# A fused two-layer block in fp32: stage order, waits and one early load rearranged in the first block

## The diff under test

Seven edits, none of which changes the arithmetic: (1) the loads of `decay` and `rgain` move from behind the third chunk of weights to ahead of the small gains; (2) ScalarE does the second quarter of S_V after `Ln` and not between `Exp` and `Ln`, and VectorE does it after `sb_logs(0)` and not before; (3) TensorE does S_V's quarter 2 after the second scores; (4) GpSimd's rotary no longer waits for `sb_logs(0)`; (5) VectorE sums three tiles of modulation ahead of the retention output, where it summed one, and two behind it; (6) Silu of the gate comes later on ScalarE, w_out's quarters 2 and 3 earlier on both engines; (7) around x1, the first two quarters of `wq` are split one step earlier, and the halves of `h_round(3)` come together behind all quarters.

```diff
@@ SyncE
+            sp.dma_start(spare[:, :], a["decay"]).then_inc(ld_early, 16)
+            sp.dma_start(rgain, a["ret_gain"].partition_broadcast(P)).then_inc(ld_early, 16)
             for k, name in enumerate(("sb_q", "sb_k", "sb_out", "g_q")):
                 sp.dma_start(small[:, k, :], a[name].partition_broadcast(P)).then_inc(ld_early, 16)
...
-            weights(RING)
-            sp.dma_start(spare[:, :], a["decay"]).then_inc(ld_decay, 16)
-            sp.dma_start(rgain, a["ret_gain"].partition_broadcast(P)).then_inc(ld_decay, 16)
-            weights(RING + 1)
...
-            for n in range(RING + 2, NTH["wq", RING]):
+            for n in range(RING, NTH["wq", RING]):
                 weights(n)
@@ TensorE
             log_stays(0)
-            token_parts("win", S_V, [2])
             pe.wait_ge(S["sb_logw"], 1)
             head_scores(4, 1).then_inc(S["sb_z"], 1)
-            token_parts("win", S_V, [3])
+            token_parts("win", S_V, [2, 3])
@@ ScalarE
-            log_break(0, beside=[1])
-            split("win", S_V, parts=[2, 3])
+            log_break(0)
+            split("win", S_V, parts=[1, 2, 3])
...
             h_round(2, only=0)
-            act.wait_ge(emptied_by["act"], emptied_count("win", R_G))
-            act.activation(proj[:, :, 3 * HW:4 * HW], proj[:, :, 3 * HW:4 * HW], ACT.Silu).then_inc(S["ret_gate"], 1)
+            split("wout", 0, parts=[2])
             act.wait_ge(S["y_centered"], 1)
             act.activation(tiles[:, 2, 0:1024].rearrange("p (b n) -> p b n", b=NB), proj[:, :, 0:HW], ACT.Square)\
                 .then_inc(S["squared"], 1)
-            split("wout", 0, parts=[2])
+            split("wout", 0, parts=[3])
+            act.wait_ge(emptied_by["act"], emptied_count("win", R_G))
+            act.activation(proj[:, :, 3 * HW:4 * HW], proj[:, :, 3 * HW:4 * HW], ACT.Silu).then_inc(S["ret_gate"], 1)
             root(16, 4, 6, "var_s", 4, "std_s")
-            split("wout", 0, parts=[3])
@@ GpSimd
             pool.wait_ge(emptied_by["act"], emptied_count("win", R_K))
-            pool.wait_ge(S["sb_ls"], 1)
@@ VectorE
-            dve.wait_ge(ld_early, 80)
+            dve.wait_ge(ld_early, 112)
...
             sum_pages(2)
-            split("win", S_V, parts=[1])
             sb_logs(0)
-            split("win", S_V, parts=[2, 3])
+            split("win", S_V, parts=[1, 2, 3])
             sb_weights(0)
...
-            dve.wait_ge(ld_decay, 32)
...
             split("wout", 0, parts=[1])
-            sum_pages(1)
+            sum_pages(3)
+            own(take_columns(M_GATE1, M_GATE1 + KC, len(FIRST_TILES) + 3 * KC))
+            dve.sem_inc(S["gate_cols"], 1)
             dve.wait_ge(S["ret_y_out"], 2)
...
             h_round(2, only=0)
             dve.tensor_tensor(yr, yr, over_heads(4), ALU.subtract).then_inc(S["y_centered"], 1)
-            sum_pages(1)
+            split("wout", 0, parts=[2])
             head_squares(4, 2, 4)
-            sum_pages(1)
-            own(take_columns(M_GATE1, M_GATE1 + KC, len(FIRST_TILES) + 3 * KC))
-            dve.sem_inc(S["gate_cols"], 1)
-            split("wout", 0, parts=[2])
+            split("wout", 0, parts=[3])
...
-            split("wout", 0, parts=[3])
             split("wout", 1, parts=[0, 1])
...
                 if b == 0:
                     dve.wait_ge(S["out_done"], 1)
                 else:
+                    split("wq", 0, parts=[0])
                     stands(dve, "wout", 1)
...
                 if b == 1:
                     dve.wait_ge(S["x1_ready"], 2)
                     dve.sem_inc(emptied_by["dve"], 2)
-                    split("wq", 0, parts=[0])
+                    split("wq", 0, parts=[1])
...
-            split("wq", 0, parts=[1])
-            h_round(3, gain=column(modc, M_SCALE2), shift=column(modc, M_SHIFT2), only=0)
             split("wq", 0, parts=[2, 3])
-            h_round(3, gain=column(modc, M_SCALE2), shift=column(modc, M_SHIFT2), only=1)
+            h_round(3, gain=column(modc, M_SCALE2), shift=column(modc, M_SHIFT2))
```

More of the change, by code:

```diff
@@ L359, in two_blocks @@
         uT = arena[:, 4096:6144].rearrange("p (s f t) -> p s f t", s=2, f=4)
-        ld_ident, ld_const, ld_x, ld_pos, ld_c, ld_gain, ld_early, ld_decay, ld_keys, ld_late, ld_cmp = (
-            sem(s) for s in ("ld_ident", "ld_const", "ld_x", "ld_pos", "ld_c", "ld_gain", "ld_early", "ld_decay", "ld_keys",
+        ld_ident, ld_const, ld_x, ld_pos, ld_c, ld_gain, ld_early, ld_keys, ld_late, ld_cmp = (
+            sem(s) for s in ("ld_ident", "ld_const", "ld_x", "ld_pos", "ld_c", "ld_gain", "ld_early", "ld_keys",
                              "ld_late", "ld_cmp"))
@@ L1222, in fill_gates, with log_break @@
                                   zeros[:, :].unsqueeze(1).to_broadcast([P, n // (P * ZEROS), ZEROS])).then_inc(gates_zeroed, 16)
-            def log_break(b4, beside=()):
+            def log_break(b4):
                 t = tiles[:, 2 * b4, :]
@@ L1229, in log_break @@
                 own(act.activation(t, t, ACT.Exp, scale=-1.0))
-                if beside:
-                    split("win", S_V, parts=beside)
                 act.activation(t, t, ACT.Ln, bias=1.0).then_inc(S["sb_L"], 1)
```

## What the kernel has to compute

```python
# modulation from c: silu(c) @ ada_w + ada_b -> shift1, scale1, gate1, shift2, scale2, gate2
h = rms_norm(x, norm1_gain) * (1.0 + scale1) + shift1
# h @ w_in (1024 x 3584): R_Q R_K R_V R_G (retention), S_Q S_K S_V (stick breaking), 512 columns each
y_ret = head_group_norm(retention(rotary(q), rotary(k), v)) * silu(g)      # decay table per head
z = q . k / sqrt(d)                                                        # stick_breaking
log_beta = log_sigmoid(z); log_stay = where(mask, log_beta - z, 0)
w = where(mask, exp(log_beta + reverse_cumsum(log_stay) - log_stay), 0);  y_sb = w @ v
x = x + gate1 * (concat([y_ret, y_sb]) @ w_out)
h2 = rms_norm(x, norm2_gain) * (1.0 + scale2) + shift2
x = x + gate2 * peer(h2)                                                   # then a second block
```

## Where the time went without the edit

| | before |
|---|---|
| median of 3 runs | 1362.45 us (1361.98 to 1363.16) |
| the profiled execution | 1361.98 us, span 1360.2 us |
| TensorE matmul busy | 1293.6 us, 95% |
| VectorE busy | 980.5 us, 72% |
| ScalarE busy | 674.0 us, 50% |
| GpSimd busy | 303.6 us, 22% |
| 116 to 128 us | TensorE busy 8.50 of 12 us, granted clock 0.72 |
| 196 to 206 us | TensorE busy 8.19 of 10 us, granted clock 0.55 |

### One profiled run, no edit

The page is one execution under the profiler, slowest core; times in us unless marked ns, Lnnn a source line. Parts: engine busy times, 40 slices in busy tenths (PEclk is TensorE's granted clock), DMA queues, the critical chain, the costliest instruction groups (busy, mean ns, idle before and its releaser), DMA issues.

```text
span 1360.2 us, 20027 instructions
## 1 busy us (share of the span) xinstructions
PE 1293.6 (95%) x8046; PEld 1151.8 (85%) x8046; DVE 980.5 (72%) x1904; ACT 674.0 (50%) x890; POOL 303.6 (22%) x186
## 2 busy tenths in 40 slices
PE   3798989999999999999999999999989998899998
PEld 3676779999999999999888888888867787799997
DVE  6988877899999799644676677667767355655554
ACT  2664544555555544444544544555445553554443
POOL 0135100188876867640000000000000040000000
PEclk8898989999999999999999999999989997999999
DMA  9964549877777778879897887878545341355552
GB/s 366 350 240 169 213 170 325 309 218 233 233 233 239 232 212 247 307 232 321 319 305 273 288 289 268 298 276 305 216 165 175 112 165 62 125 186 189 187 191 84
DMA packets 138288, 317.12 MB, mean 233 GB/s; under 512 B 24784, under 2 KB 71121, under 8 KB 132307
## 3 DMA queue, kind: packets, MB, share of 16 engines
q1 hardware_dynamic: 101106, 265.42, 54.8%
q10 hardware_dynamic: 14016, 33.56, 6.6%
q0 software_dynamic: 23072, 16.86, 6.5%
HBM read 280.61 MB, written 35.20 MB: 232 GB/s over the span
## 4 chain that ended last, share of the span: by engine, by line
PE 84%; DVE 12%; ACT 2%; issue 1%; DMA 1%; DVEq 0%; SPq 0%; ACTq 0%
PE ps L627 11%; PE ps L629 11%; PE ps L628 11%; PE ps L616 10%; PE ps L615 10%; PE ps L617 10%; PE ps L593 3%; PE ps L594 3%; PE ps L595 3%; DVE w_lo L1633 2%; DVE peer_arena L2044 2%; DVE peer_arena L2043 2%; PE ps L957 1%; DVE arena L1713 1%; PE ps L976 1%
## 5 line engine op out<-in xcount | busy, mean ns | idle before, releaser
L1633 DVE TENSOR_TENSOR w_lo<-wring,w_hi 128x1024 fp32r<-128x1024 f32 (+1 forms) x404 | 493.3, 1226 | 219.5 <-ACT w_hi L1168 215.8
L1168 ACT CAST w_hi<-wring 128x1024 fp32r<-128x1024 f32 (+1 forms) x404 | 420.0, 1045 | 317.7 <-PE ps L617 212.9
L615 PE MATMUL ps<-hT_hi,w_hi 128*128 128x256 f32 x1344 | 377.0, 281 | 0.1
L616 PE MATMUL ps<-hT_lo,w_hi 128*128 128x256 f32 x1344 | 376.0, 280 | 0.0
L617 PE MATMUL ps<-hT_hi,w_lo 128*128 128x256 f32 x1344 | 375.2, 279 | 0.0
L1585 POOL DMA_INDIRECT gates_of_second<-late x128 | 246.7, 1927 | 137.2 <-DMA gates_of_second<-zeros 56.1
L615 PEld LDWEIGHTS ps<-hT_hi,w_hi 128*128 128x128 f32 x1344 | 252.5, 188 | 0.6 <-DVE w_lo L1633 0.2
L616 PEld LDWEIGHTS ps<-hT_lo,w_hi 128*128 128x128 f32 x1344 | 252.3, 188 | 0.3
L627 PE MATMUL ps<-w_hi,a_hi 128*128 128x512 f32 x640 | 252.0, 394 | 0.0
L617 PEld LDWEIGHTS ps<-hT_hi,w_lo 128*128 128x128 f32 x1344 | 251.6, 187 | 0.0
L629 PE MATMUL ps<-w_hi,a_lo 128*128 128x512 f32 x640 | 250.6, 392 | 0.0
(11 more groups left out here) (313 smaller groups left out, 1420.9 us busy)
## 6 DMA issues: line engine op xcount, KB each, us to landing
wring<-in_peer_down SPq DMA_DIRECT2D x32, 2048.0 KB, 8.2
wring<-in_peer_up SPq DMA_DIRECT2D x32, 2048.0 KB, 7.9
wring<-in_w_in SPq DMA_DIRECT2D x12, 2048.0 KB, 8.9
pages<-in_ada_t POOLq DMA_DIRECT2D x32, 512.0 KB, 5.0
acts_by_expert<-pages ACTq DMA_DIRECT2D x32, 512.0 KB, 3.3
peer_arena<-acts_by_expert SPq DMA_DIRECT2D x32, 512.0 KB, 8.7
wring<-in_w_up SPq DMA_DIRECT2D x8, 2048.0 KB, 8.7
wring<-in_w_down SPq DMA_DIRECT2D x8, 2048.0 KB, 7.9
```

What stands on the lines that cost most here:

```text
L615: pe.matmul(o, hi[:, k, :], hT_hi[:, k, :], start=(k == 0), stop=False)
L616: pe.matmul(o, hi[:, k, :], hT_lo[:, k, :], start=False, stop=False)
L1168: act.copy(split_part(kind, w_hi, u, width(kind, j)), part_of(kind, wring[:, n % RING, :], u, width(kind, j))).then_inc(split_hi, 1)
L1633: dve.tensor_tensor(lo, part_of(kind, wring[:, n % RING, :], u, width(kind, j)), hi, ALU.subtract)\
```

## Expected

TensorE, 95% busy, was taken to carry the end, idling only where the ScalarE and VectorE chain is late. Terms 2 + 1.5 + 2.4 + 0.7, about +6.5 us, less 1 us for slack, gave 1368.0 us, range 1361.5 to 1373.0.

## Measured

Change in run time: +0.9%.

The changed kernel takes 1373.81 us, median of 16 runs (1364.04 to 1376.38), against 1360.95 us for the kernel before (16 runs, 1356.69 to 1363.16): a ratio of 1.009, interval 1.0075 to 1.0104, so 10 to 14 us slower, about 12.2 us by the ratio. The profiled execution took 1368.99 us with a span of 1367.0 us.

The account below looks back on a forecast made before the run.

Parts of the forecast that it names:

- Four places where TensorE is kept waiting: Third weight chunk, S_V's second quarter, hT_lo and the second block's gating: 2 + 1.5 + 2.4 + 0.7, about +6.5 us.
- the load order: Decay and gain delay the third weight chunk about 3 us; first scores' copy +2 us, 1 us off for VectorE's slack.
- the log stage: Stick breaking: TensorE waits for S_V's second quarter and the log weights, part returns before second cumulative sums; net +1.5 us.
- The clock: Shorter wait before the second cumulative sums keeps granted clock up; with first term absorbed, some 3 us back, about 1359 us.
- The sums ahead of the reduce: Two more tile sums and gate columns before a reduce with 0.18 us of slack delay hT_lo, which releases TensorE: +2.4 us.
- The quarter of wq ahead of the second gating: On VectorE, idle 0.85 us there; the quarter's high part arrives late in that gap: +0.7 us.

## Afterwards

### Why the prediction had the direction and not the size

About +5.5 us was forecast, 1368.0 us with a range to 1373.0; measured were +12.2 us and a median of 1373.81 us. Four places where TensorE is kept waiting were named, and a longer wait stands at each of them. The size failed: first in the load order, sized at 2 us less 1 us of slack where it measured 5.0 us, and then in the lower clock behind added waits, which was priced at nothing.

**The main cause.** The slowdown comes from three delays on the chain through ScalarE and VectorE that feeds TensorE in the first 210 us, carried to an end that a 95% busy TensorE sets. The largest by the ratios is the order of the loads (decay and gain ahead of the small gains, and with these ahead of the third chunk of weights): alone it makes the kernel 5.0 us slower (ratio 1.0037, interval 1.0023 to 1.005), and the change without it is 7.8 us slower instead of 12.2. The edits from the retention output on give 3.7 us alone (1.0027, 1.0012 to 1.0042), which the interval does not separate from the loads, and the log stage 1.0 us (1.0007, 0.9989 to 1.0025), which it does not separate from nothing. Together 9.7 us; the other 2.5 us are within the intervals of these four ratios and were not resolved. The clock is a candidate for them that no run isolates: the mean granted clock was 0.970 over 34 executions of the changed kernel and over the 6 of the change with the loads put back, against 0.974 for the kernel before and 0.973 to 0.975 for each part alone. Among the executions of the changed kernel themselves 0.001 of granted clock goes with about 1 us.

**The loads were sized at +2 us, less 1 us for slack; they cost 5.0.** The step was that 1.25 MB at about 400 GB/s delay the third weight chunk by 3 us, and VectorE's slack takes up part. Both halves of it failed. With decay and gain alone moved ahead, the chunk was 4.7 us late (59.95 against 55.27 us), and in the whole change 5.6 us (60.84 us). The rate was one error: 407 GB/s from 44 to 48 us, with decay and gain alone moved ahead, is what all queues moved. GpSimd's modulation tiles took 0.57 MB of these 1.63 MB, and the loads of SyncE about 265 GB/s; at that rate 1.25 MB take 4.9 us, an estimate. In the whole change, where the small loads of the compression stand ahead of the chunk too, its issue also slipped from 43.75 to 46.98 us. The slack was the other error, and no smaller: none was there. VectorE's program has the reciprocal, the normalization and the next quarter behind the quarter of that chunk, so it stood idle for it:

```profile
61.91 1.23 DVE L1627 TENSOR_TENSOR w_lo<-wring,w_hi 128x1024 fp32r<-128x1024 f32 x1 [6.47 <-ACT w_hi L1165]
```

It ran without a gap from there to the copy, in either kernel, so it had no idle time with which to catch up: the copy that the first scores need was 5.5 us late (81.15 against 75.61 us) for a chunk 5.6 us late. TensorE waited 1.0 us for it before the first scores, and 2.2 us at 63.29 us for the weights of the late chunk themselves, which the forecast did not name. An engine's program without gaps hands on a delay whole. The forecast had read the same density as a partial buffer. The small loads of the compression ahead of the chunk, on their own, changed nothing that the runs resolve (ratio 0.9994, interval 0.9979 to 1.0009).

The Trainium skill, "DMA: Bandwidth & Descriptors", Queues, rings and completion order, says that each DMA engine consumes its descriptors in ring order. The trace agrees: with decay and gain put ahead in the same queue, the chunk behind them came 4.7 us late.

**The log stage was sized at +1.5 us; alone it measured +1.0 us (-1.5 to 3.4),** and its trace came 2.6 us late to the expert-up stage. The steps up to TensorE held: it waited 3.9 us for S_V's second quarter and 1.8 us for the log weights, and the 6.2 us that it used to wait before the second cumulative sums disappeared. But those waits add up to less than before, and by waits alone nothing would be lost. What stayed behind goes with the clock: from 80 to 135 us the granted clock was 0.88 where it had been 0.94, though executions of kernels with equal code up to there differ by 0.03. So the term came near the measured size in part by luck. In the changed kernel the mask beside GpSimd's rotary took 2.37 us where it had taken 1.29, and three quarters of weights 2.2 us each, where one away from the rotary takes 1.22 us.

The Trainium skill, "SBUF — State Buffer", Who interferes with whom, says that a VectorE instruction with two SBUF inputs contends with a GpSimd instruction that reads SBUF, and one with at most one SBUF input outside the 2-port modes does not. The trace agrees: the quarters and the mask, with both inputs in SBUF, lengthened, and the instruction of the second logs that takes one input from PSUM (ps) kept its 1.75 us beside the rotary:

```profile
122.21 1.75 DVE L1780 SCALAR_TENSOR_TENSOR arena<-ps,arena 128x1536 f32<-128x1536 f32 x1
```

**The sums ahead of the reduce were sized at +2.4 us.** The step was that two more sums of modulation and the gate columns stand ahead of a reduce with 0.18 us of slack, and so ahead of hT_lo, which releases TensorE. Its wait for hT_lo went from 2.6 to 5.0 us, with these sums alone as with the whole change: exact as a wait. The effect on the end was not resolved for the sums by themselves (+1.2 us, interval -1.1 to 3.4).

**The quarter of wq ahead of the second gating was sized at +0.7 us.** The wait for the diagonal of the second block of tokens, which stands behind that gating, went from 3.0 to 3.8 us. The sums, this quarter and the moved Silu together cost 3.7 us alone (1.6 to 5.7), against 3.1 us in the forecast.

**The clock was named only as a way to a faster kernel.** Here it cost. The waits of TensorE up to 250 us grew by 6.9 us (43.4 to 50.3), but the expert-up stage, behind all changed code, began 10.8 us late (659.2 against 648.4 us). The other 3.9 us are, by subtraction, mostly products at the lower clock; they are 5.7 us if the 1.8 us of wait are left out that only stand where transposes ran faster than before. Behind a new wait of 2.2 us they started 0.43 us apart for about 3 us (1.2 GHz) before they were 0.23 us apart (2.4 GHz), and behind a new wait of 3.9 us again. With the order of the loads alone changed, waits grew by 3.0 us and the expert-up stage came 7.0 us late; the granted clock was 0.52 from 85 to 90 us, where the kernel before has 1.00. A wait added to TensorE has to be priced with the slow products that can stand behind it.

### What to carry to other kernels

A large load moved ahead in a full queue delays what stands behind it, by its bytes over the rate that this queue gets and not the rate of all queues together. A consumer that runs without gaps passes the delay on whole: here no idle time stood behind the delayed step to take it up. Look for slack at the exact instruction that releases TensorE; 0.18 us of slack ahead of a reduce turned two moved sums into 2.4 us of waiting. When several small reorderings are made together, time each alone: here one was within the noise of the timed runs (+1.0 us), and the largest was a change of load order for data first read at 140.82 us in the kernel before, some 85 us after the chunk that it held up (55.27 us). Then time them together, since the parts need not add up (9.7 us of 12.2).

### What the runs showed beyond that

The second half of the program, untouched by the change, differed between profiled executions by as much as single edits do. From the first product of the expert-up stage to the last product of its line it took 705.1 us before (648.4 to 1353.5), 706.4 us with the order of the loads alone changed (655.4 to 1361.8), and 700.8 us with decay and gain alone moved ahead (652.2 to 1353.0). The granted clock from 1100 to 1150 us was 0.80 in the first two and 0.93 in the last:

```profile
1100.00:1150.00 50.00, 40.95 (x252) 35.80 (x251) 29.39 (x60) 22.04 (x57) 16.51 (x7) 0.93 0.32 116
```

So a difference of 4 us between two spans can come from this stretch, and a comparison of two traces should be made at a marker that ends the changed stage.
